# One weight transfer instead of two, a scaling shared by two engines, later early parameters and 18 warm-up products at the start of an encoder step

## The edit

Chunk 0 comes in one transfer, and gb0 waits for all of it. The gain of tiles 4 to 7 of xg200 is multiplied in by one VectorE instruction, ahead of the squares of that half, instead of four ScalarE instructions. The early parameters (168 KB: masks and state of the convolution, biases of the GLU) are issued behind chunk 3 and the first two token tiles instead of ahead of chunk 3. There are 18 warm-up products instead of 14.

```diff
-WARM_UP = 14
+WARM_UP = 18
...
-            for h in range(2):
-                w = slice(4 * P * h, 4 * P * h + 4 * P)
-                sp.dma_start(ring[:, 0, w], a["wstream"][0][:, w]).then_inc(w_in[0] if h else first_half, 16)
-            load_chunk(1)
-            load_chunk(2)
-            sp.dma_start(prm[:, 0:N_EARLY], a["prm"][:, 0:N_EARLY]).then_inc(prm_early, 16)
-            load_chunk(3)
+            for c in range(4):
+                load_chunk(c)
             load_x(SAMPLE)
             load_x(0)
+            sp.dma_start(prm[:, 0:N_EARLY], a["prm"][:, 0:N_EARLY]).then_inc(prm_early, 16)
...
                 act.wait_ge(g1_in, 16)
-                for k in range(KT):
-                    if k % 4 == 0:
-                        act.wait_ge(x200_in[k // 4], 16)
+                act.wait_ge(x200_in[0], 16)
+                for k in range(KT // 2):
                     act.activation(xg200[:, k, :], x200[:, k, :], ACT.Copy, scale=g1[:, k:k + 1]).then_inc(xg_done, 1)
...
                     dve.wait_ge(x200_in[h], 16)
+                    if h:
+                        dve.wait_ge(g1_in, 16)
+                        dve.tensor_tensor(xg200[:, y, :], x200[:, y, :], g1[:, y].unsqueeze(2).to_broadcast([P, 4, UN]), ALU.mult
+                                          ).then_inc(xg_half, 1)
                     dve.tensor_tensor(sq200[:, y, :], x200[:, y, :], x200[:, y, :], ALU.mult).then_inc(sq200_done, 1)
...
-                dve.wait_ge(xg_done, KT)
+                dve.wait_ge(xg_done, KT // 2)
+                dve.wait_ge(xg_half, 1)
...
-                    pe.wait_ge(first_half, 16)
+                    chunk_in(pe, C_GB[0])
                     for k in range(KT):
-                        if k == 4:
-                            chunk_in(pe, C_GB[0])
-                        pe.wait_ge(xg_done, k + 1)
+                        if k < KT // 2:
+                            pe.wait_ge(xg_done, k + 1)
+                        else:
+                            pe.wait_ge(xg_half, 1)
```

More of the change, by code:

```diff
@@ L368, in build @@
         x_in = [sem(f"x_in{i}") for i in range(3)]
-        first_half = sem("first_half")
+        xg_half = sem("xg_half")
         w_in = [sem(f"w_in{i}") for i in range(NSLOT)]
```

## What the kernel has to compute

```python
def rmsnorm(x, g):
    y = xf * lax.rsqrt(jnp.mean(xf * xf, axis=-1, keepdims=True) + EPS)
    return (y * g).astype(x.dtype)
...
h = rmsnorm(x, norm1_g)
proj = h @ w_in + b_in
q, k, v, glu_a, glu_b, g_attn, g_conv = jnp.split(proj, SPLITS, axis=-1)
...
u = glu_a * jax.nn.sigmoid(glu_b)
c, new_conv = causal_dwconv(u, conv_buf, dw_w, dw_b)
```

## Where the time went without the edit

| what | us |
|---|---|
| kernel before, median of 3 runs | 376.93 |
| profiled execution, span of the slowest core (6) | 376.4 |
| TensorE busy in that span (96%) | 360.6 |
| VectorE busy (70%) | 263.6 |
| ScalarE busy (58%) | 216.6 |

### Its profile

How to read it: one execution, slowest core, us unless ns; L and a number is a source line. 1 busy time by engine, 2 the same in 40 slices (tenths; PEclk the granted TensorE clock), 3 DMA queues, 4 the chain that set the end, 5 groups by cost and what they waited for, 6 DMA issues and landing times.

```text
span 376.4 us, 7531 instructions; the slowest of 8 cores (371.7 to 376.4 us)
## 1 busy us (share of the span) xinstructions
PE 360.6 (96%) x2897; PEld 332.0 (88%) x2897; DVE 263.6 (70%) x513; ACT 216.6 (58%) x458; POOL 49.2 (13%) x99
## 2 busy tenths in 40 slices
PE   5999999999999999999999999999999999979993
PEld 4998777889999998889895989999999999969982
DVE  3457988995987792875572736957778687587674
ACT  4158544308455558597474334756767775757551
POOL 0014012000020000000000002323322232321111
PEclk9899999999999999999999999999999999989998
DMA  7997357804918093896853437998999999999901
GB/s 184 311 335 240 108 199 192 254 0 127 267 56 242 37 280 142 236 278 189 235 154 110 125 102 197 281 319 265 271 308 278 318 270 315 290 259 315 290 12 60
DMA packets 24995, 79.53 MB, mean 211 GB/s; under 512 B 4088, under 2 KB 5240, under 8 KB 24448
## 3 DMA queue, kind: packets, MB, share of 16 engines
q1 hardware_dynamic: 24672, 78.91, 70.0%
q10 hardware_dynamic: 288, 0.15, 0.1%
HBM read 77.43 MB, written 1.62 MB: 210 GB/s over the span
## 4 chain that ended last, share of the span: by engine, by line
PE 80%; DVE 8%; ACT 4%; DMA 4%; issue 2%; SPq 0%; DVEq 0%; POOL 0%; ACTq 0%
PE bank L1390 23%; PE bank L1445 13%; PE bank L1622 11%; PE bank L1380 9%; PE bank L1625 5%; DMA ring<-in_wstream 4%; PE bank L1541 2%; PE bank L1532 2%; PE bank L1618 2%; PE bank L1520 2%; PE bank L1553 2%; PE bank L1568 2%; PE bank L1500 2%; PE bank L1409 1%; DVE flo L1235 1%
## 5 line engine op out<-in xcount | busy, mean ns | idle before, releaser
L1390 PE MATMUL bank<-h,ring 128*128 128x140 f32 (+1 forms) x432 | 60.3, 295 | 0.2 <-DVE h L1033 0.2
L1390 PEld LDWEIGHTS bank<-h,ring 128*128 128x128 f32 x432 | 57.5, 190 | 1.1 <-issue 0.5
L1235 DVE TENSOR_TENSOR flo<-ring,fhi 128x1024 bf16<-128x1024 f32 x42 | 50.5, 1227 | 10.6 <-ACT fhi L873 10.6
L1390 PE MATMUL bank<-xn,ring 128*128 128x140 f32 x448 | 56.3, 284 | 0.0
L1390 PEld LDWEIGHTS bank<-xn,ring 128*128 128x128 f32 x448 | 54.3, 190 | 0.0
L873 ACT ACTIVATE fhi<-ring 128x1024 fp32r<-128x1024 f32 x42 | 42.9, 1050 | 7.8 <-DMA ring<-in_wstream 7.8
L1102 DVE SCALAR_TENSOR_TENSOR c_sb<-u_sb,prm,c_sb 128x170 f32<-128x170 f32 x120 | 39.1, 393 | 0.0
L1622 PE MATMUL bank<-gparts,fhi 128*128 128x276 f32 x176 | 30.9, 313 | 0.9 <-POOL gparts L655 0.9
L1445 PE MATMUL bank<-hhi,whi 128*128 128x384 f32 (+1 forms) x96 | 31.4, 328 | 0.0
L1445 PE MATMUL bank<-hhi,wlo 128*128 128x384 f32 (+1 forms) x96 | 31.3, 326 | 0.0
L1445 PE MATMUL bank<-hlo,whi 128*128 128x384 f32 (+1 forms) x96 | 31.3, 326 | 0.0
(11 more groups left out here) (198 smaller groups left out, 672.2 us busy)
## 6 DMA issues: line engine op xcount, KB each, us to landing
ring<-in_wstream SPq DMA_DIRECT2D x117, 512.0 KB, 6.6
xst<-in_xw SPq DMA_DIRECT2D x8, 512.0 KB, 5.9
ck<-in_ck SPq DMA_DIRECT2D x4, 1024.0 KB, 8.5
cv<-in_cv SPq DMA_DIRECT2D x2, 1536.0 KB, 13.8
x<-in_x SPq DMA_DIRECT2D x2, 400.0 KB, 4.8
cv<-in_cv SPq DMA_DIRECT2D x1, 768.0 KB, 8.5
prm<-in_prm SPq DMA_DIRECT2D x1, 767.5 KB, 9.0
x<-in_x SPq DMA_DIRECT2D x1, 560.0 KB, 7.0
```

The lines of the kernel that those rows point to most:

```text
L1235: dve.tensor_tensor(flo[:, s % NPART, :], chunk(SPLIT[s], 0, KT * P), fhi[:, s % NPART, :].bitcast(F32), ALU.subtract).then_inc(flo_done, 1)
L1390: mm = pe.matmul(out_of(name)[:, at:at + n], chunk(c, k), x[:, k, :], start=(k == 0), stop=(k == KT - 1))
```

## A guess before measuring

It took TensorE on the slowest core as the bound: waiting for the first weights, then busy for almost the whole span. Minus 1.5 plus 0.4 gave about minus 1.1 us, so 375.8 us, range 373.8 to 377.6.

## Timing with the edit

Change in run time: +5.1%.

In the measurement that stands against the prediction, the kernel after took 396.05 us (median of 6 executions, 395.67 to 428.36), the kernel before 377.16 us (375.96 to 395.16, 6 executions). The ratio is 1.0513, interval 1.0479 to 1.0547. All ratios here leave out executions in which one die ran slower than the other at a lower clock, but two executions of the kernel after, of 396.10 and 395.99 us, had cores at a lower clock on both dies and stayed in, so this first ratio sets them against four executions of the kernel before of 375.96 to 377.40 us.

The account below looks back on a forecast made before the run.

Parts of the forecast that it names:

- the one on the other side: At gb0: the shorter pause still lowers the clock, as on core 4, and gb0 starts up to 1 us later; about 377.9 us.
- gb0 at full clock: First products on the slowest core: added warm-up fills 1 to 1.4 us of idle; if the clock holds, gb0 loses 1.3 to 1.65 us.
- The 3.31 us of core 5: Time gb0 needs on core 5, idle for only 0.46 us before it, set against 4.62 us on the slowest core.
- The later start of gb0: The whole chunk must land before gb0, so its start moves by 0 to 1.3 us, by estimate 0.4 us later.
- VectorE's scaling and the later parameters: Scaling ends at about 8.3 instead of 8.84, ahead of the weights: no gain; parameters needed only past 25 us: no cost.
- Most of it reaches the end: Most of the about 1.1 us gained at the start shortens the whole span, as cores with an early gb2 have short spans.

## Afterwards

### Why the prediction was wrong

The forecast was 375.8 us (373.8 to 377.6), a gain of about 1.1 us; measured were 396.05 us.

**The main cause of the 396 us** is that a pair of neighbouring cores, in some executions more, was granted only 0.81 of the TensorE clock for much of the execution. In the profiled one it was cores 4 and 5, from 13.4 to 172 us, and they ended at 393.9 and 392.9 us, the other six at 371.2 to 373.9. All six executions of that measurement had such cores; of the kernel before, two of six took 394.57 and 395.16 us. It is not what the change does to the time as a rule: the same kernel, unchanged, took 376.92 us beside 376.89 in a later measurement (ratio 0.9998, 0.9975 to 1.0021) and 376.71 beside 376.95 in another, on another chip (0.9992, 0.9965 to 1.0019). The kernel before falls in the same way, in 9 of its 85 later executions, the kernel after in 4 of 23. For the kernel before the share was 0 of 25, 2 of 25 and 7 of 35 in three measurements on three chips; whether the chip, the hour or chance makes that difference is not shown.

What stays open is what sets off the fall, and whether the change makes it more frequent on a chip that is prone to it. If both kernels had the same share in the first measurement (8 of 12) and the executions fell independently of each other, all six of after would be among the eight in 15 of 495 draws, or 3%. In the last measurement, side by side on one chip, the shares were alike (7 of 35 and 3 of 13), but a moderate difference would not show in so few. The conditions of the first measurement were not met again. No single part of the change is shown to bring the fall: with the 18 products alone none of ten executions fell, with the rest alone one of ten, with the whole change but the scaling on ScalarE one of ten, with the products and the VectorE scaling two of ten.

The Trainium skill, TensorE: Matmul & The Clock Gate, in the part on the clock gate, tells of a peak-current limiter that takes a die to 13/16 of the clock once three of its cores run dense products. The level agrees: 0.81 in this trace. Its reach differs: here two cores of a die fell and the other two kept 0.997, the clock came back at 172 us with TensorE still busy, and most executions of the same program showed no fall. That the limiter is what acted here is not shown.

**The step that failed** is the one on the other side: the prediction gave as its strongest way to a longer time that the clock falls in gb0, the first group of products, all the same and gb0 starts 1 us later, for 377.9 us. It priced the clock only by what it costs within gb0, between 1.00 and 0.50, and had no term for a fall of a pair of cores to 0.81 over 158 us, which cost 20 us. The times of before held a hint: one of the three was 394.57 us. Nor do the later times inside the stated range confirm the rest of the sum, as the unchanged kernel before lies in that range too.

**gb0 at full clock: right, with one row misread.** It forecast 1.3 to 1.65 us off gb0. gb0 went from 4.62 to 2.97 us on the slowest core of before, and took 2.97 or 2.98 on all 24 traced cores of the kernel after. The four more warm-up products do it: with them alone, gb0 took 2.87 to 2.98 us on all eight cores, and without them, the rest of the change kept, over 4 us on two of eight. The 3.31 us of core 5, from which the lower figure of 1.3 comes, is not a gb0 at full clock without a wait. Its weight loads stand still for 0.37 us in the middle, until the second half of the chunk lands. On that core the second half was waited for, though the prediction said that it never was:

```profile
9.25 1.31 PEld L1409 LDWEIGHTS bank<-xg,ring 128*128 128x128 f32 x8 [0.37 <-DMA ring<-in_wstream]
```

**The later start of gb0: small, as forecast, its size not told from noise.** It forecast 0.4 us for the one transfer. With the chunk in two halves the mean starts of four traces (8.96, 8.48, 8.63, 8.40 us, leaving out the kernel with the warm-up held back) average 8.62; with one transfer those of five (8.97, 8.62, 8.86, 8.74, 8.80, leaving out the kernel with gb0 held back) average 8.80. That is 0.2 us, within what single traces differ by.

**VectorE's scaling and the later parameters: nothing, as forecast.** The scaling ends at 7.77 us, the weights land at 8.96. With the scaling back on ScalarE the kernel took 376.57 us (0.9981, 0.9945 to 1.0016) beside 376.92 for the unchanged kernel after. No run moved the parameters alone. From gb2, the first group on the normalised tokens, to the down projection the two undisturbed traces of the unchanged kernel after take 310.00 and 309.92 us, the two of before 309.96 and 309.90, so nothing is seen to be held up by them.

**"Most of it reaches the end": right for a delay, not seen for the gain.** With gb0 held back until chunk 3 had landed, gb2 started 6.1 us later and the kernel took 6.5 us longer. Over 78 traced cores that kept their clock, of ten traces (all but that of the kernel with gb0 held back), a straight line through start of the down projection and span has a slope of 0.91, with a correlation of 0.59. But the 1.1 us came from one execution in which six of eight cores had the half clock in gb0; in the second traced execution of the kernel before it was three. Cores that were at full clock before gain nothing, and the time is that of the slowest of eight, whose order changes behind the start: spans of cores that start the down projection before 324.7 us run from 370.6 to 374.5. In core 1 of the second trace of the kernel before the clock averages 0.62 in 330 to 334 us, behind waits for VectorE and GpSimd in that stage:

```profile
330.00:334.00 4.00, 3.25 (x18) 2.95 (x18) 4.00 (x4) 2.23 (x3) 0.00 (x0) 0.62 0.90 247
```

So the forecast gain of 1.1 us (a ratio of 0.997) was too large for a typical execution: the measured ratios are 0.9998 and 0.9992, of which the second's interval still allows 0.997. That the slowest of eight decides is not the whole account. The mean of the eight spans, over the executions without a fallen core, was no shorter after the change either: 373.64 us beside 373.33 in one measurement, 373.53 beside 373.16 in the other. What takes back the 0.25 us seen in the traces at the down projection stays open. With TensorE's warm-up held back until the first half of the tokens lands, gb0 is at full clock as well, but starts at 10.0 us. Then gb2 starts at 16.12 us on average, between the 15.29 and 16.46 of the two traces of before, and the kernel took 377.28 us (1.0011, 0.9996 to 1.0027): the later start takes back what the held clock gives.

### What to carry to other kernels

Before a difference of some per cent is put down to an edit, look at span and mean clock of every core: two cores 20 us behind the others with TensorE at 0.92 and no new wait are a clock that was granted lower, and the same two programs must be timed again on other chips. A cost that hits each core by chance (here the half clock in the first group, on six cores in one execution and on three in the next) has to be counted over several executions before its removal is priced, and a gain that only some of eight cores have counts only where those are the slowest. When one execution of the kernel before lies 5% above its median, ask what it is: it may be what the next measurement consists of.

### What the runs showed of the hardware

TensorE's granted clock has a third level here, 0.81 of 2.4 GHz, beside 0.50 and 1.00. Cores with a lower mean clock came mostly in pairs of neighbours (0 and 1, 2 and 3, 4 and 5, 6 and 7) or as a whole die. Executions of 392.5 to 396.5 us had one or two pairs at a mean of about 0.92, those of 410 to 418 us a pair at 0.85 to 0.88, and those of 426 to 429 us two or four cores at a mean of 0.81 to 0.82, which is the level itself, so for nearly the whole span (worked out from the means, not seen in a trace). At 0.81 a core did 770 product instructions in 152 us where another did 927, 17% fewer.

The pause that costs the clock is not told by its length alone. In the first trace of the kernel before, core 0 was idle for 2.81 us and kept full clock through gb0 (2.97 us), core 4 for 2.12 us and lost it (4.66 us). With 14 warm-up products that start at 1.16 us, 11 of 24 traced cores lost it, behind pauses of 1.91 to 3.87 us. With 18 products none of 48 traced cores did (gb0 held back left out), though seven of them were idle for 1.91 to 2.46 us.
